# Scores of two heads as separate 64-row products, keys without zero padding, absent keys masked in the bias table

### What does this kernel compute?

```python
def swa_mixer(h, w_qkv, q_gain, k_gain, sinks, w_o, rel_bias):
    ...
    q = rms_norm(q.reshape(B, S, N_HEADS, HEAD_DIM), q_gain)
    k = rms_norm(k.reshape(B, S, N_KV_HEADS, HEAD_DIM), k_gain)
    ...
    scores = jnp.einsum('bnqhgd,bnkhd->bnhgqk', q, kb).astype(jnp.float32) * (HEAD_DIM ** -0.5)
    ...
    scores = scores + bias
    ...
    valid = ((dist >= 0) & (dist < WINDOW))[None] & ((blk > 0) | (kk >= BLOCK))
    scores = jnp.where(valid[None, :, None, None], scores, -jnp.inf)
    ...
    m = jnp.maximum(jnp.max(scores, axis=-1, keepdims=True), sink)
    p = jnp.exp(scores - m)
    denom = jnp.sum(p, axis=-1, keepdims=True) + jnp.exp(sink - m)
    p = (p / denom).astype(vb.dtype)
    o = jnp.einsum('bnhgqk,bnkhd->bnqhgd', p, vb).reshape(B, S, N_HEADS * HEAD_DIM)
    return o @ w_o
```

### Which lines change?

The scores of a pair become two products of 64 rows and 196 columns, one in each half of the partitions, written to different banks. The key tile holds no zeros, is written by one ScalarE instruction over 128 partitions instead of two over 64, and GpSimd no longer clears it. The one-row mask products go; VectorE adds the mask to the bias table in four instructions during the first MLP's down-projection. The bank order of the second group changes, and only its second half waits for the values. VectorE's scaling waits once for each half of a group (four products) where it waited for each pair.

```diff
-S_BANKS = ((0, 2, 3, 6), (4, 5, 7, 1))
+S_BANKS = ((0, 2, 3, 6), (4, 1, 5, 7))
...
             pool.wait_ge(out_free, A_DN0 + KT)
-            for part in (k_t, v_z):
-                pool.memset(part[:], 0.0).then_inc(kv_zeroed, 1)
+            pool.memset(v_z[:], 0.0).then_inc(kv_zeroed, 1)
...
-            act.wait_ge(rows_landed, 16)
-            act.activation(beyond[:].rearrange("p (x n) -> p x n", x=2),
-                           rowp[0:1, PR_KEYS:PR_KEYS + WIN].unsqueeze(1).broadcast_to([1, 2, WIN]), ACT.Copy)\
-                .then_inc(beyond_ready, 1)
-            act.activation(ones_r[:], ones[0:1, 0:NQ], ACT.Copy).then_inc(beyond_ready, 1)
...
             through(C_Q + 3)
-            act.wait_ge(kv_zeroed, 2)
...
-            for x in range(2):
-                part = slice(x * HD, (x + 1) * HD)
-                act.activation(k_t[part, :, x, :], ps[part, 6, 0:2 * WIN].rearrange("p (c n) -> p c n", c=2), ACT.Copy,
-                               scale=qk_gain[part, :]).then_inc(k_placed, 1)
+            act.activation(k_t.rearrange("p c n -> p (c n)"), ps[:, 6, 0:2 * WIN], ACT.Copy,
+                           scale=qk_gain[:]).then_inc(k_placed, 1)
...
+            def mask_bias(n):
+
+                four = slice(4 * n, 4 * n + 4)
+                if n == 0:
+                    dve.wait_ge(bias_landed, 16)
+                    dve.wait_ge(rows_landed, 16)
+                table = bias[0:NQ, four, 0:BACK]
+                dve.tensor_tensor(table, table, rowp[0:NQ, PR_KEYS:PR_KEYS + BACK].unsqueeze(1)
+                                  .broadcast_to([NQ, 4, BACK]), ALU.add).then_inc(bias_masked, 1)
+
             for m in range(KT):
                 advance(ahead_of(C_DN0, PAIRS, m))
+                if 3 <= m < 7:
+                    mask_bias(m - 3)
...
-                    dve.wait_ge(s_full, 4 * c + i // 2 + 1)
+                    if i % 4 == 0:
+                        dve.wait_ge(s_full, 8 * c + i + 4)
                     dve.scalar_tensor_tensor(out=s[0:NQ, c, i, :],
-                                             in0=ps[0:NQ, S_BANKS[c][i // 2], i % 2 * WIN:(i % 2 + 1) * WIN],
+                                             in0=ps[0:NQ, S_BANKS[c][i // 4 * 2 + i % 2], i // 2 % 2 * WIN:(i // 2 % 2 + 1) * WIN],
...
-                if c == 1:
+                if c == 1 and some.start == 2:
                     pe.wait_ge(v_placed_z, 2)
-                pe.wait_ge(beyond_ready, 2)
-                keys = k_t[:, c].rearrange("p x n -> p (x n)")
                 for i in some:
-                    scores_at = ps[0:NQ, S_BANKS[c][i], 0:2 * WIN]
-                    pe.matmul(scores_at, ones_r[0:1, :], beyond[0:1, :], start=True, stop=False)
-                    pe.matmul(scores_at, qt[:, c, i * NQ:(i + 1) * NQ], keys, start=False, stop=True).then_inc(s_full, 1)
+                    at = i % 2 * WIN
+                    for x in range(2):
+                        part = slice(x * HD, (x + 1) * HD)
+                        pe.matmul(ps[0:NQ, S_BANKS[c][i // 2 * 2 + x], at:at + WIN], qt[part, c, i * NQ:(i + 1) * NQ],
+                                  k_t[part, c, :], start=True, stop=True).then_inc(s_full, 1)
```

More of the change, by code:

```diff
@@ L181, in build @@
         k_stat = sb("k_stat", [P, 3, 2 * KV_HEADS])
-        k_t = sb("k_t", [P, 2, 2, WIN])
+        k_t = sb("k_t", [P, 2, 2, WIN])[:, 0]
         v_z = sb("v_z", [P, 2, 2, 3, HD])
@@ L233, in build @@
         valid_sb = sb("valid_sb", [P, 1])
-        beyond = sb("beyond", [1, 2 * WIN], F32R)
-        ones_r = sb("ones_r", [1, NQ], F32R)
         squares = [sq[:, 0, :], sq[:, 1, :]] + [mix_w[:, i, 0:XW] for i in range(6)]
@@ L336, in build @@
         prod_lo = sem("prod_lo")
-        beyond_ready = sem("beyond_ready")
+        bias_masked = sem("bias_masked")
         kv_zeroed = sem("kv_zeroed")
@@ L1157, in place_v @@
                 dve.wait_ge(chunk_used, C_VAL + 2)
-                dve.wait_ge(kv_zeroed, 2)
+                dve.wait_ge(kv_zeroed, 1)
                 for t, n in tiles:
@@ L1210, in place_o @@
                                 ps[:, O_BANKS[1 + half], 0:2 * NQ]).then_inc(o_placed, 1)
-            dve.wait_ge(bias_landed, 16)
+            dve.wait_ge(bias_masked, HEADS // 4)
             shift_scores(0, 0)
@@ L1552, in scores @@
             def scores(c, some):
-                pe.wait_ge(k_placed, 2)
+                pe.wait_ge(k_placed, 1)
                 pe.wait_ge(qt_placed, c + 1)
```

### What does the profiler show before the change?

One profiled execution on the slowest core, in us unless ns is written; L12 is line 12 of the kernel. 1 busy time (PEld: TensorE's weight loads), 2 busy tenths in 40 slices (PEclk: granted clock), 3 DMA queues, 4 the chain that ended last, 5 costly groups with the idle time before them and its releaser, 6 DMA issues. The chain is left out here.

```text
span 473.0 us, 7925 instructions; the slowest of 8 cores (470.0 to 473.0 us)
## 1 busy us (share of the span) xinstructions
PE 456.6 (97%) x2822; PEld 383.9 (81%) x2822; DVE 385.8 (82%) x651; ACT 306.3 (65%) x537; POOL 210.6 (45%) x219
## 2 busy tenths in 40 slices
PE   7899999998999999999999999999999999999994
PEld 7889999998999999999999899983754454555552
DVE  2787878897576999999999976598885888888992
ACT  4755568865355797887877635437742987777970
POOL 0454405666133035465564722254200277777880
PEclk9899999999999999999999999999999999999999
DMA  8899998652797877766667685764644899999970
GB/s 229 299 282 329 228 270 267 202 180 91 237 342 245 252 254 226 245 192 223 217 210 231 185 266 181 253 203 167 201 155 140 295 330 339 324 326 324 337 254 24
DMA packets 33354, 112.98 MB, mean 239 GB/s; under 512 B 3673, under 2 KB 6281, under 8 KB 33315
## 3 DMA queue, kind: packets, MB, share of 16 engines
q1 hardware_dynamic: 30960, 110.40, 71.6%
q10 hardware_dynamic: 2227, 2.03, 2.5%
q0 software_dynamic: 128, 0.05, 0.1%
HBM read 111.02 MB, written 1.45 MB: 238 GB/s over the span
## 5 line engine op out<-in xcount | busy, mean ns | idle before, releaser
L896 DVE TENSOR_TENSOR w_l<-raw_a,w_h 128x1024 fp32r<-128x1024 f32 x127 | 160.6, 1283 | 24.9 <-ACT w_h L639 24.4
L1315 PE MATMUL ps<-hn_s,w_h 128*128 128x392 f32 x480 | 142.8, 367 | 0.4
L639 ACT ACTIVATE w_h<-raw_a 128x1024 fp32r<-128x1024 f32 x127 | 130.2, 1047 | 9.4 <-DMA raw_a<-stream 5.6
L1316 PE MATMUL ps<-hn_s,w_l 128*128 128x196 f32 x480 | 121.1, 252 | 0.0
L1316 PEld LDWEIGHTS ps<-hn_s,w_l 128*128 128x128 f32 x480 | 91.7, 191 | 0.0
L1315 PEld LDWEIGHTS ps<-hn_s,w_h 128*128 128x128 f32 x480 | 90.1, 188 | 1.9 <-issue 1.6
L1315 PE MATMUL ps<-act_s,w_h 128*128 128x392 f32 x304 | 89.2, 365 | 2.5 <-issue 1.3
L1316 PE MATMUL ps<-act_s,w_l 128*128 128x196 f32 x304 | 76.7, 252 | 0.0
L896 DVE TENSOR_TENSOR w_l<-raw_b,w_h 128x1024 fp32r<-128x1024 f32 x54 | 67.1, 1267 | 11.1 <-ACT w_h L639 11.1
L1315 PEld LDWEIGHTS ps<-act_s,w_h 128*128 128x128 f32 x304 | 57.1, 188 | 3.6 <-issue 1.9
L569 POOL TENSOR_TENSOR ff_p<-ff_c 128x196 f32<-128x196 f32 x22 | 32.9, 1495 | 58.3 <-ACT ff_c L739 58.3
(11 more groups left out here) (195 smaller groups left out, 796.0 us busy)
## 6 DMA issues: line engine op xcount, KB each, us to landing
raw_a<-stream SPq DMA_DIRECT2D x136, 512.0 KB, 6.6
raw_b<-stream SPq DMA_DIRECT2D x64, 512.0 KB, 6.1
mix_w<-ws_t SPq DMA_DIRECT2D x4, 520.0 KB, 7.5
mix_b<-b_s SPq DMA_DIRECT2D x4, 392.0 KB, 8.4
rel_lines<-line_sb ACTq DMA_DIRECT2D x1, 1138.5 KB, 14.7
h<-x_t SPq DMA_DIRECT2D x2, 520.0 KB, 6.1
bias<-rel_lines ACTq DMA_DIRECT2D x1, 845.2 KB
out<-h SPq DMA_DIRECT2D x2, 138.0 KB
```

What stands on the lines that cost most here:

```text
L639: act.activation(halves(c)[0], raw(c), ACT.Copy).then_inc(hi_split, 1)
L896: dve.tensor_tensor(halves(c)[1], raw(c), halves(c)[0].bitcast(F32), ALU.subtract)\
L1315: pe.matmul(both, stat_h, mov, start=start, stop=False)
L1316: return pe.matmul(both[:, 0], stat_l, mov_h, start=False, stop=stop)
```

### How fast was the old version?

| What | Value |
|---|---|
| Median time of 3 runs | 473.84 us |
| The profiled execution's time | 474.77 us |
| Its span, slowest core (core 3) | 473.0 us |
| Spans of the 8 cores | 470.0 to 473.0 us |
| Granted clock, mean of each core | 0.993 to 0.999 |
| TensorE busy | 456.6 us (97%) |
| VectorE busy | 385.8 us (82%) |
| ScalarE busy | 306.3 us (65%) |
| GpSimd busy | 210.6 us (45%) |
| TensorE busy, 322 to 360 us of the span | 37.88 of 38 us |
| DMA engines' busy share, 350 to 360 us | 0.18 |
| DMA engines' busy share, 380 to 450 us | 0.94 to 1.00 |
| Weight load of a score product (128x69), core 0 | 138 ns |
| VectorE, 69x512 addition | 0.69 us |

### What happened to the run time?

Run time stayed within half a per cent, up by 0.36%.

| | Kernel before | Changed kernel |
|---|---|---|
| Median of 7 runs | 473.84 us | 476.19 us (lowest 475.05) |
| Ratio, with its 95% interval | | 1.0036 (1.0024 to 1.0049) |
| Spans of the 8 cores, profiled execution | 470.0 to 473.0 us | 470.9 to 474.3 us |
| Mean granted clock of the cores | 0.993 to 0.999 | 0.985 to 0.991 |

The kernel is slower by 0.36%: 1.0036 times 473.84 is 475.5 us, 1.7 us more. Three of the seven executions, in which cores of one die ran at a lower clock throughout, are left out of the ratio. Measured again beside other kernels, the same program took 474.62 us against 473.88, a ratio of 1.0019 (1.0005 to 1.0033). The prediction was 471.6 us.

What follows compares the result with a forecast made beforehand. TensorE was taken to bound the kernel where the change acts, as far as VectorE keeps up. The weighing's 2.1 us earlier start, with little added later, summed to 2.2 us off 473.84: 471.6 us, range 470.2 to 473.1.

Steps and rivals of the forecast that it cites:

- What bounds the stage: Between 322 and 360 us TensorE, busy 37.88 of 38 us, sets the pace as far as VectorE keeps up.
- The price of a pair of scores: On TensorE, 1.13 us falls to 0.76 (3.0 us saved in all) or about 0.4 if halves overlap (5.8 us saved).
- The wait itself: Ahead of weighing group 0's values, TensorE waits if the array halves overlap; the start, about 341.3 us, is the same either way.
- Where VectorE lets the weighing start: Weighing group 0's values needs VectorE's copies of transposed probabilities; its start moves from 343.39 to about 341.3, by 2.1 us.
- VectorE's wait of 0.61 us: Before the weighing of group 0's values, VectorE wins back its 0.61 us wait.
- ScalarE's relief: No wait for GpSimd's clearing and one key instruction of 0.6 us instead of 1.18 for two win VectorE about 1 us.
- The mask additions: Four additions of about 0.7 us fall into VectorE's waits for TensorE in the down-projection and should be free.
- later stages would move with it: Later stages follow the earlier start, since weight slots are full at 350 to 360 us and freed by TensorE.
- the second group's later scores add little: These scores lie beside VectorE's softmax, which sets the output projection's pace, so shortening them adds little.
- The rival named for a slower kernel: In the scores, 32 passes expose weight loads of 0.14 us each: pair 1.3 us, total 475.3 us; chance of slower 0.04.

### Why was the prediction wrong?

**The main cause.** The shorter scores let TensorE run ahead of VectorE, and a wait of 2.7 us opened ahead of the weighing of the first four pairs' values (group 0). In that wait, or just behind it, TensorE's granted clock fell from 1.00 to 0.50. The products behind the wait then ran at half speed: the weighing of group 0's values took 4.02 us in place of 2.03, and two pairs of scores 1.58 us in place of 0.89. With the wait filled by ten products that compute nothing, and nothing else brought forward, the clock stayed at 1.00, those took 2.11 and 0.89 us, and the kernel took 472.45 us, 0.27% less than the kernel before (interval 0.17 to 0.38%), where the changed kernel took 476.19 (0.36% more; 474.62 and 0.19% in a second measurement). Without the fall of the clock the change is worth about 1.5 us at the last addition (155.45 to 153.95 us after VectorE starts to multiply the hidden state by its gain, the mark from which all milestones here are counted); the fall takes back 2.6 (156.6). At the second MLP all eight cores show it: 53.5 us before, 54.6 to 54.9 after, 52.0 with the wait filled.

**What bounds the stage: right for the kernel before, no longer for the changed one.** The prediction said that TensorE does. It was busy for 37.88 of 38 us there. In the changed kernel it was done with the scores ahead of the weighing 28.93 us after the mark (31.62 less the wait of 2.69), where it had begun the weighing at 32.52, and VectorE's copies set the start from then on.

**The price of a pair of scores: right, as one of two prices.** The prediction gave 1.13 us before, and 0.76 or 0.4 us after, depending on whether the two halves of the array work at once. Measured: 1.55 us for four pairs, 0.39 each. The Trainium skill, "TensorE: Matmul & The Clock Gate", Part 3, says that products whose operands start in different row groups run at the same time; the trace agrees with that 1.55 us.

**The wait itself: foreseen, but priced at nothing. This is the step that failed.** The prediction said that the weighing would start at the same moment "whether the halves overlap or not, and TensorE waits there if they do". It took the wait for idle time between two fixed points. But a wait of TensorE also sets the speed of what follows it: 1.9 us on the weighing, 0.7 on the scores, 2.4 us at the start of the projection (+34.70 with the wait filled, +37.08 without). The Trainium skill, same page, "HAM oscillation — how this bites in real kernels", tells of waits for DMA between bursts of products that make the burst behind them start at the low clock. The trace agrees with the 0.50 from 342 to 348 us, behind a wait of 2.69 us for VectorE, which is shorter than the waits told of there. With every score product issued twice, the kernel took 474.23 us, the wait was 1.78 us, the clock stayed at 1.00, and the projection started 2.0 us earlier than in the changed kernel: more work, and an earlier end of the stage.

**Where VectorE lets the weighing start: mis-sized.** Predicted was 2.1 us earlier, measured 0.90 (32.52 to 31.62 us after the mark). The lack lies in one term. VectorE's wait of 0.61 us went, as predicted. ScalarE's relief (keys written by one instruction, no wait for GpSimd's clearing) was to bring the softmax forward by 1 us; it came 0.27 us later (17.76 to 18.03). ScalarE did get faster: the keys were ready at 13.74 in place of 14.90. But VectorE now issued its two low-half subtractions without the gap of 0.26 us. GpSimd's root of the queries' means, a tensor_tensor with two inputs, then took 3.61 us where it had taken 2.48, and the softmax waits for it. With ScalarE's relief taken back alone the kernel took 473.88 us, the root took 2.48 us and the softmax started at 17.43. The Trainium skill, "SBUF — State Buffer", "Who interferes with whom", says that GpSimd and VectorE share a pair of ports under an exclusive lock. The trace agrees in the end of the root, 1.49 or 1.50 us after the end of VectorE's subtraction in both kernels. It does not agree the other way round: the second subtraction, beside the root that was already running, took 1.23 us where the first took 1.22. No run here isolates the ports, so that the gap sets the root's time is shown, and why it does is not.

**The mask additions: right.** They were to be free. The four of 0.68 us lie in VectorE's waits for TensorE in the down-projection; the wait behind one shrank from 1.26 to 0.66 us.

**That later stages would move with it: right.** What the output projection's start gains or loses stays to the last addition, within a few tenths: -1.64 us becomes -1.5 with the wait filled, +0.74 becomes +1.1 without (earliest core of the one, slowest core of the other).

**That the second group's later scores add little: mis-sized.** With the wait filled, the projection started 3.08 us after the weighing, before the change 3.82, so 0.74 us more were won there. Two pairs of scores shorter by 0.74 us each would give 1.5, so about half of it arrived.

With both defects mended (the wait filled and ScalarE's relief taken back) the kernel took 472.04 us, close to the 471.6 predicted, but this closeness is in part luck: the weighing came 1.5 us earlier instead of 2.1, and the 0.74 us behind it made up for that.

**The rival named for a slower kernel: wrong.** It said that exposed weight loads make a pair take 1.3 us. The time came out near its 475.3 us, by luck: a pair costs 0.39 us.

Still open: how much is gained in time by taking ScalarE's relief back alone (473.88 us; its interval lies below that of the changed kernel's first measurement and overlaps with that of the second), since the moment at which the clock falls differs from core to core; and how long a wait this stage can bear, since the run with the wait of 1.78 us also had more products ahead of it. A reordering that fills the wait with useful work was not tried.

### What carries over to other kernels?

When work is taken from TensorE, find the next wait it will run into and ask how long that wait becomes; a wait that was not there before can lower the clock for the products behind it, and this can cost more than the work removed. If a new wait cannot be avoided, put useful work there, or even throwaway products (here ten of them, 2.5 us in a 2.7 us wait, turned a loss of 0.36% into a gain of 0.27%). And an earlier start of one helper engine is a gain only if it does not close the gap that another one was using.

### What did the runs show of the hardware?

- The granted clock fell to 0.50 at waits of 2.69 us for VectorE, on all eight cores, and did not fall at waits of 1.78 to 1.80 us in the same place, with twice the score products ahead of them. It fell at different moments from core to core, on some only when TensorE was busy again behind the wait, so that the same eight passes took 2.53 to 4.02 us in one execution.
- Ten throwaway f32 products of 128x120 in that wait (2.49 us) held the clock at 1.00 on all eight cores.
- Two f32 products of 64 rows and 196 columns, in the two halves of the partitions and writing to different banks, took 0.39 us together.
- A root of 69x8 elements on GpSimd took 2.48 us beside VectorE subtractions with a gap of 0.26 us between them, and 3.61 us beside the same two without a gap. It ended 1.50 us after the first of the two subtractions with the gap, and 1.49 us after both without it; the second subtraction, beside the root, took 1.23 us where the first took 1.22.
